# Block 1's conv input made in block 0, the sample's late part a block later, and the copies of u issued by SyncE

## What was changed

It does the following.

- Block 1's x tiles are loaded, scaled and transposed in block 0, behind weight chunk 12 and ahead of the memory's weights and of the memory itself. Their loads have more buffers (a fifth x buffer, two more `xh`).
- Block 1's `gb` and `ab` projections and its `glu` run in block 0, behind the sample's first three banks and ahead of `memory_kv`; block 1 starts with q.
- The sample's late part moves by one block: its five later banks and its group A to the end of block 1, its convolution and layernorm to block 2. Its u waits in a small buffer (`ub_s`), and its conv state is loaded by GpSimd at the end of block 0.
- GpSimd makes the sample's scale between the second and third store of block 0's u, and builds the conv taps ahead of the stores. `u_in` of block 0 is issued by SyncE.
- In the later blocks SyncE issues the store of u and its copies ahead of the stores of y.
- At the end of block 2 the first `gb` and `ab` of block 3 are placed ahead of the output projection, and their `glu` behind its first tile.
- At the blocks' ends VectorE does `bg * silu(za)` of j = 1 ahead of the layernorm elements and the rest of `conv_a` behind them; `za` 1 goes ahead of `weighted`; the last transposes of the next block's x go ahead of `za` 2.

```diff
-PREP = [("p", 0, t) for t in range(4)] + [("s", 0, 0), ("m", 0, 0), ("m", 0, 1)]
-PREP += [("p", b, t) for b in (1, 2, 3) for t in range(4)]
+PREP = [("p", 0, t) for t in range(4)] + [("s", 0, 0)] + [("p", 1, t) for t in range(4)] + [("m", 0, 0), ("m", 0, 1)]
+PREP += [("p", b, t) for b in (2, 3) for t in range(4)]
...
-NEXT = [PREP[7:11], PREP[11:15], PREP[15:19], []]
+NEXT = [[], PREP[11:15], PREP[15:19], []]
+
+SB = 1
...
# tensor_program, block 0 behind zb 2
                 if b == 0:
-                    transposes("m", 0, 1)
-                    for key, chunks in S_BANKS[:3]:
-                        project_s(key, chunks)
+                    for t in range(3):
+                        project_s(*S_BANKS[t])
+                        transposes("p", 1, t)
+
+                    project(1, "gb", 0, slice(0, 256))
+                    transposes("p", 1, 3)
+                    project(1, "ab", 0, slice(0, 256))
+                    project(1, "gb", 0, slice(256, 512))
+                    project(1, "ab", 0, slice(256, 512))
+                    for j in (1, 2):
+                        project(1, "gb", j)
+                        project(1, "ab", j)
+                        transposes("m", 0, j - 1)
                     memory_kv()
...
# tensor_program, the end of a block
-                if b == 0:
+                if b == SB:
                     for key, chunks in S_BANKS[3:]:
                         project_s(key, chunks)
+                if b == 2:
+
+                    project(3, "gb", 0)
+                    project(3, "ab", 0)
                 out_proj(b, (0, 1))
...
# vector_program, the front of block 0
                 if b == 0:
+                    scale_x("s", 0, 0)
+                    cast_w(9)
+                    copy_h("s", 0, 0)
                     cast_w(10)
-                    scale_x("s", 0, 0)
                     cast_w(11)
+                    cast_w(12)
+                    scale_x("p", 1, 0)
+                    scale_x("p", 1, 1)
+                    copy_h("p", 1, 0)
+                    scale_x("p", 1, 2)
+                    copy_h("p", 1, 1)
+                    scale_x("p", 1, 3)
+                    copy_h("p", 1, 2)
+                    copy_h("p", 1, 3)
+                    glu_s()
+                    cast_w(13)
+                    cast_w(14)
                     scale_x("m", 0, 0)
-                    cast_w(12)
-                    copy_h("s", 0, 0)
+                    cast_w(15)
+                    glu(1, 0)
...
# vector_program, the end of a block
                 conv_a_in(b, 1)
-                conv_a(b, 1)
+                gate_a_out(b, 1)
...
                 ln_elem(b)
+                conv_a(b, 1)
...
# pool_program
+            on.wait_ge(v_ht, 4)
+            for j in range(3):
+                taps(j)
...
                 if b == 0:
-                    for j in range(3):
-                        u_out(pool, on, 0, j)
-                        taps(j)
-                    pool.dma_start(out=ubuf_s, in_=scb[:, :, :], max_dma_last_dim=4096).then_inc(d_scb, 16)
-                    u_in(pool, on, 0)
-                    for k in PREP[4:7]:
+                    u_out(pool, on, 0, 0)
+                    u_out(pool, on, 0, 1)
+                    rsqrt_x(*PREP[4])
+                    u_out(pool, on, 0, 2)
+                    for k in PREP[5:9]:
                         rsqrt_x(*k)
 
                     on.wait_ge(*w_loaded(13))
-                    for i in range(3):
+                    load_wa(0)
+                    for k in PREP[9:11]:
+                        rsqrt_x(*k)
+                    for i in (1, 2):
                         load_wa(i)
...
# sync_program
             load_x("s", 0, 0)
+            for i in range(8, 13):
+                load_w(i)
+            for t in range(4):
+                load_x("p", 1, t)
+            for i in range(13, 17):
+                load_w(i)
             load_x("m", 0, 0)
             load_x("m", 0, 1)
-            for i in range(8, 17):
-                load_w(i)
+            u_in(sp, on, 0)
...
             for b in range(4):
                 if b:
-                    for t in range(4):
+                    if b == 3:
+                        store_y(b - 1, 0)
+                        load_res(S, 0)
+                    if b != 1:
+                        for j in range(3):
+                            u_out(sp, on, b, j)
+                    u_in(sp, on, b)
+
+                    for t in range(1 if b == 3 else 0, 4):
                         store_y(b - 1, t)
-                    if b == 3:
-                        load_res(S, 0)
-                    for j in range(3):
-                        u_out(sp, on, b, j)
-                    u_in(sp, on, b)
```

More of the change, by code:

```diff
@@ L13 @@
 EPS = 1e-6
+S = "s"
 NCORES = 8
@@ L231, in build_nc @@
         d_idf, d_gfin, d_cst, d_sca, d_scb, d_wout, d_zero = (sem("dma_" + n) for n in ("ident", "gfin", "cst", "sca", "scb", "wout", "zero"))
-        d_x = [sem("dma_x%d" % i) for i in range(4)]
+        d_x = [sem("dma_x%d" % i) for i in range(5)]
         d_wa = [sem("dma_wa%d" % i) for i in range(3)]
@@ L244, in build_nc, with x_home @@
         d_small = [sem("dma_small%d" % i) for i in range(5)]
+        def x_home(n):
+            return {2: 2, 3: 3, 7: 3, 8: 4}.get(n, n % 2)
         def x_tile(k):
             n = NP[k]
[L249 to L253, removed]
+            h = x_home(n)
+            return (x_first + [x_yq])[h], d_x[h], 16 * sum(1 for i in range(n + 1) if x_home(i) == h)
         def x_before(n):
-            return {4: 0, 5: 1, 6: 3, 7: 5, 8: 4}.get(n, n - 2)
+            same = [i for i in range(n) if x_home(i) == x_home(n)]
+            return same[-1] if same else None
         def x_res(k):
@@ L277, in xh_of @@
         def xh_of(n):
-            return yq[n - 2] if 2 <= n < 4 else xh[n % 2][:, :]
+            if n in (2, 3):
+                return yq[n - 2]
+            if n in (7, 8):
+                return p_t[:, n - 7, :]
+            return xh[n % 2][:, :]
         def xh_before(n):
-            return None if n < 4 else n - 4 if n < 6 else n - 2
+            return {4: 0, 5: 1, 6: 4, 9: 5, 10: 6}.get(n, n - 2 if n > 10 else None)
         def seqs(ap, w):
@@ L373, in u_in @@
         def u_in(e, on, b):
-            n = {0: 1, S: 1, 1: 2, 2: 3, 3: 4}[b]
             if b == S:
-                on.wait_ge(*full("out", 0, 3, 1))
+                on.wait_ge(*full("out", SB, 3, 1))
+            elif b == SB + 1:
+                on.wait_ge(*full("s_conv"))
             elif b:
                 on.wait_ge(*full("out", b - 1, 3, 1))
-            if b == 1:
-                on.wait_ge(*full("s_conv"))
-                on.wait_ge(d_uw0[2], 16)
             for j in range(3):
-                on.wait_ge((d_uw0 if b == 0 else d_uw)[j], 16 * n)
+                on.wait_ge(d_uw0[j], 16)
+                if b:
+                    on.wait_ge(d_uw[j], 16 * UW_N[b])
                 for t in range(4):
@@ L603, in tensor_program @@
                     project(b, "gb", 0, slice(0, 256))
+                    transposes("p", 0, 3)
                     project(b, "ab", 0, slice(0, 256))
@@ L621, in tensor_program @@
                 project(b, "q", 1)
-                if b == 1:
+                if b == SB + 1:
                     conv_s()
                 project(b, "zx", 0)
-                project(b, "zx", 1)
                 if b == 0:
                     transposes("s", 0, 0)
-                if b == 1:
+                project(b, "zx", 1)
+                if b == SB + 1:
                     ln_stats_s()
                 project(b, "zb", 0)
-                if b == 0:
-                    transposes("m", 0, 0)
                 project(b, "zb", 1)
-                if b == 1:
+                if b == SB + 1:
                     ln_spread_s()
@@ L661, in tensor_program @@
                     weighted_s(g0)
-                turn_p(b, 2)
+                if b in (1, 2):
+                    turn_p(b, 2)
                 project(b, "bg", 0)
+                if b in (0, 3):
+                    turn_p(b, 2)
                 ln_stats(b)
@@ L722, in tanh @@
             def tanh(b, j):
-                if b >= 1:
+                if b == 1:
+                    on.wait_ge(v_s, DVE_S["glu32"])
+                elif b:
                     on.wait_ge(v_cgv, by3(b - 1, 2))
-                if b == 1:
+                if b == SB + 1:
                     on.wait_ge(v_s, DVE_S["cgv"])
@@ L857, in conv_out_s @@
             def conv_out_s():
-                on.wait_ge(*full("o", 0, 1))
+                on.wait_ge(*full("o", SB, 1))
                 on.wait_ge(*full("s_conv"))
@@ L894, in scalar_program @@
                 for j in range(3):
-                    tanh(b, j)
+                    if b in (0, 2) or (b == 3 and j):
+                        tanh(b, j)
                     if b == 0 and j < 2:
@@ L899, in scalar_program @@
                     out_square(S, 0)
```

(79 more changed lines are left out.)

117 lines of the change are left out of this document (55 added, 62 removed).

## The program it belongs to

```python
h = rmsnorm(x, g_norm)                      # x: 2048 x 1024 (prompt), 128 x 1024 (sample) per core
bg, cg, v, za, ab, gb, zb, q, zx = split(h @ w_in)     # 384 columns each, q and zx 256
out_a = bg * dwconv3(cg * v) * silu(za)
u     = ab * sigmoid(gb)                    # conv input of group B
out_b = silu(layernorm(dwconv31(u))) * silu(zb)
out_x = cross_attn(q, k, v) * silu(zx)      # k, v = rmsnorm(mem) @ w_mem, 256 tokens, 4 heads
y     = rmsnorm(x + concat(out_a, out_b, out_x) @ w_out, g_final)
# the sample does the same with its own conv states and its own k and v from caches
```

## The kernel as it stood

| | before |
|---|---|
| time, median of 3 runs | 378.09 us (377.27 to 378.66) |
| profiled execution, its own time | 377.41 us |
| profiled execution, span of the slowest core (core 4) | 375.8 us |
| spans of the eight cores | 369.5 to 375.8 us |
| TensorE busy | 319.8 us (85%) |
| VectorE busy | 240.2 us (64%) |
| ScalarE busy | 163.0 us (43%) |
| GpSimd busy | 64.1 us (17%) |
| moved by DMA | 59.75 MB |
| waits of TensorE for scaled x ahead of transposes (`xh`), in all and the longest | 19.2 us, 10.5 us |
| waits of the output projection for out_a (L1071) | 3.5 us in 2 |

### One profiled run, no edit

The page is one execution under the profiler, slowest core; times in us unless marked ns, Lnnn a source line. Parts: engine busy times, 40 slices in busy tenths (PEclk is TensorE's granted clock), DMA queues, the critical chain, the costliest instruction groups (busy, mean ns, idle before and its releaser), DMA issues.

```text
span 375.8 us, 7265 instructions; the slowest of 8 cores (369.5 to 375.8 us)
## 1 busy us (share of the span) xinstructions
PE 319.8 (85%) x2365; PEld 162.8 (43%) x2400; DVE 240.2 (64%) x466; ACT 163.0 (43%) x350; POOL 64.1 (17%) x124
## 2 busy tenths in 40 slices
PE   0497277978998999999997999999979999989992
PEld 0363036434457445445453444445534444444440
DVE  0632274267999673279999732589996621688974
ACT  3554024298232234498252334793242323961331
POOL 3215870001210111001200221003002101001021
PEclk9999859889999999999999999999999999999998
DMA  6999999999959559696500278993001559600014
GB/s 182 281 329 308 260 255 209 166 207 208 143 119 231 166 118 320 142 247 213 135 35 0 105 144 185 221 292 62 0 3 56 183 143 241 222 3 0 2 54 169
DMA packets 26484, 59.75 MB, mean 159 GB/s; under 512 B 3280, under 2 KB 12128, under 8 KB 26432
## 3 DMA queue, kind: packets, MB, share of 16 engines
q1 hardware_dynamic: 19728, 46.07, 41.0%
q0 software_dynamic: 5856, 12.52, 20.6%
q10 hardware_dynamic: 864, 0.69, 0.7%
HBM read 57.38 MB, written 12.34 MB: 186 GB/s over the span
## 4 chain that ended last, share of the span: by engine, by line
PE 46%; DVE 23%; issue 13%; DMA 9%; ACT 3%; POOL 2%; SPq 1%; DVEq 1%; ACTq 1%; POOLq 0%
PE pb L417 23%; PE pb L505 12%; DMA stg<-w_in 7%; PE pb L430 3%; DVE acc L1062 3%; DVE hT L983 2%; DVE sza L1067 2%; DMA ud<-ubuf 2%; DVE p L1023 2%; DVE cb L1050 2%; DVE acc L1058 1%; DVE u L1101 1%; PE pb L517 1%; DVE yy L1095 1%; DVE u L1107 1%
## 5 line engine op out<-in xcount | busy, mean ns | idle before, releaser
L417 PE MATMUL pb<-hT,win 128*128 128x512 bf16 (+1 forms) x788 | 179.3, 381 | 6.6 <-DVE win L989 4.0
L417 PEld LDWEIGHTS pb<-hT,win 128*128 128x128 bf16 x816 | 78.9, 100 | 96.0 <-issue 13.9
L505 PE MATMUL pb<-wout,u 128*128 128x512 bf16 x249 | 56.6, 379 | 6.6 <-DVE u L1071 3.5
L816 ACT ACTIVATE yq<-stg 128x1024 bf16<-128x1024 f32 x17 | 18.0, 1057 | 57.8 <-DVE stg L1124 57.8
L505 PEld LDWEIGHTS pb<-wout,u 128*128 128x128 bf16 x256 | 24.7, 98 | 36.5 <-issue 9.4
L785 ACT ACTIVATE p<-pb,nmx 128x256 bf16<-128x256 f32 x64 | 30.0, 509 | 3.3 <-DVE nmx L1014 3.3
L1014 DVE TENSOR_REDUCE nmx<-pb 128x2 f32<-128x512 f32 x32 | 20.6, 685 | 14.7 <-PE pb L441 14.6
L1124 DVE TENSOR_TENSOR stg<-stg,pb 128x512 f32<-128x512 f32 x34 | 22.9, 684 | 11.2 <-PE pb L505 10.6
L1115 DVE SCALAR_TENSOR_TENSOR stg<-stg,rs,gfin 128x1024 f32<-128x1024 f32 (+1 forms) x18 | 21.9, 1223 | 10.8 <-POOL rs L1347 10.8
L404 PE MATMUL pb<-idb,xh 128*128 128x128 bf16 x136 | 12.1, 240 | 19.2 <-DVE xh L963 19.2
L1344 POOL TENSOR_SCALAR rs<-ss 128x1 f32<-128x1 f32 x17 | 5.0, 296 | 123.6 <-ACT yq L816 123.6
(11 more groups left out here) (147 smaller groups left out, 395.7 us busy)
## 6 DMA issues: line engine op xcount, KB each, us to landing
stg<-xp SPq DMA_DIRECT2D x16, 512.0 KB, 12.9
yp<-stg SPq DMA_DIRECT2D x15, 512.0 KB, 2.8
xpr<-xp SPq DMA_DIRECT2D x14, 512.0 KB, 9.0
stg<-w_in SPq DMA_DIRECT2D x13, 512.0 KB, 13.7
u<-ud SPq DMA_DIRECT2D x27, 135.0 KB, 4.6
win<-w_in POOLq DMA_DIRECT2D x3, 1024.0 KB, 27.8
stg<-w_mem SPq DMA_DIRECT2D x4, 512.0 KB, 11.8
wout<-w_out POOLq DMA_DIRECT2D x1, 2048.0 KB, 49.9
```

The lines of the kernel that those rows point to most:

```text
L417: i = pe.matmul(p[:, cols], lhsT=win[:, c, k, :], rhs=hT[b % 2][:, k, cols], start=(k == 0), stop=(k == 7))
L505: i = pe.matmul(banks[t, half][:], lhsT=o[:, k, t * 128:(t + 1) * 128], rhs=wout[:, k, half * 512:(half + 1) * 512], start=(k == 0), stop= ...
L816: act.activation(out=yq[2], in_=x_res((b, t))[0], func=AF.Square, accum_out=ss2[:, n % 4:n % 4 + 1]).then_inc(c_sq2, 1)
```

## On the chip

Change in run time: -2.7%.

The kernel after takes 368.72 us, the kernel before 378.38 us beside it. The ratio is 0.9727, with a 95% interval of 0.9664 to 0.9789: about 10 us faster. The median is over all four runs of the kernel after, one of which took 403.31 us with the cores of one die at a clock of 0.82 to 0.86; the ratio is over the other three. The forecast was 363.5 us with a range of 357 to 371.

The account below looks back on a forecast made before the run. TensorE sets the time, busy 319.8 of 375.8 us. Stall 7.9, clock 3.1 and 1.5, and block ends 3 sum to 15.5 us won; with about 1 us given back that leaves 363.5 us, range 357 to 371.

Parts of the forecast that it names:

- This stall should go: about 7.9 us: Before the sample's transposes, 41.5 to 49.43 us: scaling ahead of the third store removes TensorE's 7.92 us without work.
- Moved work counts once, what is won is idle time alone: Block 1's six projections (10.6 us) filling the gap, and the sample's late part, are moved work; only idle time is won.
- about 3.1 and 1.5 us less: Early stretch: TensorE's 12.03 us busy at clock 0.74 and 16.57 us at 0.91 shrink this much at full clock.
- The ends of blocks: Blocks 1 and 2: output projection waits 1.73 us each for VectorE; earlier gate product and block 3's projections save about 3 us.
- Give back about 1 us: Lost because 2 MB of block 1's x load before the memory's weights and VectorE handles four tiles between casts.
- The way to a slower kernel: Full DMA engines: 2 MB of x (8 us) delay memory's and copied-in weights, about 382 us; chance of slower 0.04.
- its terms for the first stretch: First 80 us: 7.9 us from the removed stall, 3.1 and 1.5 us from running at full clock.

## Afterwards

### Why the time came within the range, and which terms were wrong

The main cause of the measured gain (ratio 0.9727, about 10 us) is that 10.6 us of block 1's projections, the fill, now run in a stretch of block 0 in which TensorE would otherwise wait for loads. With the whole change except those projections the ratio to before was 1.0001 (0.9957 to 1.0046). With only the stall ahead of the sample's transposes removed in the kernel before (GpSimd's small scales made ahead of its copies of u) it was 1.0042 (1.0006 to 1.0078). Up to the first scores of block 0 TensorE is idle 29.2 us before, 31.1 us in the kernel without those projections and 19.4 us after, on the slowest core of each; the medians of the eight cores are 28.4, 28.5 and 18.2 us. What the projections would win with the stall left in place was not run, nor were most of the other rearrangements one by one, so their parts in the sum are readings of traces. From 20 to 100 us the DMA engines of the kernel after and of all six experiments are full, or nearly so (shares of 0.93 to 1.07 in windows of 20 us, but for one window of 0.64).

Point by point:

- "This stall should go: about 7.9 us" was the step that missed in its reason. The stall went, but removing it by itself is worth nothing. The trace of the kernel with only the stall removed shows the scores 7.5 us earlier, and then a wait of 7.63 us for the first copied-in weights; the cg projection that needs them starts at 77.66 us, and at 77.67 us in before. In before these weights were issued at 52.71 us and landed at 72.1, 5.5 us ahead of this use; with the stall removed they were issued at 49.37 us and landed at 77.5. On all eight cores they took 26.7 to 31.8 us instead of 18.6 to 24.1. So the limit is not one that stands in the trace of before: the load came later when the work ahead of it moved up. The forecast took the wait of before as won and did not ask what would happen to the loads behind it. Which traffic delays this load is open; block 1's first two x tiles were issued at 41.11 us instead of 50.85, ahead of it, and that was not tried alone. The timeline of TensorE in before has the use of these weights without a wait for the load:

```profile
73.09 0.40 PE L441 MATMUL pb<-KT,qT 64*128 64x256 bf16 x4 [0.62 <-ACT KT L824]
...
77.67 1.67 PE L417 MATMUL pb<-hT,win 128*128 128x512 bf16 x7 [0.16 <-issue]
```

- "Moved work counts once, what is won is idle time alone" is sound as bookkeeping: 9.9 us of idle time went from the stretch up to the first scores. But the forecast gave the fill no part in that. Without the fill the idle time is back in full, as a wait of 9.90 and 1.73 us for the memory's tiles.
- The clock, "about 3.1 and 1.5 us less": from 40 to 80 us the granted clock did rise, from 0.74 and 0.91 to 1.00. Up to the first scores TensorE is busy 7.9 us more (43.9 and 51.7 us), where 10.6 us of projections and 1.8 us of transposes were moved in, so about 4.5 us came from the clock. Over the whole kernel it gave nothing: the medians of the dies are 0.979 and 0.977 before, 0.979 and 0.978 after. New waits were followed by new drops. After the wait of 3.75 us for a copy of u, 32 matmuls of the convolution took 3.12 us, where 32 at full clock take 1.91. After waits of 1.64 and 1.65 us, 45 matmuls of the output projection took 11.56 us instead of 9.87. The Trainium skill, "TensorE: Matmul & The Clock Gate", Part 1, says that a gate holds TensorE's clock at 1.2 GHz when it has been idle and lets 2.4 GHz through when it has been busy. The traces agree: eight matmuls of 512 columns took 3.57 us at the lower level, after an idle time of 7.63 us, and 1.89 us at the higher one.
- The ends of blocks, "about 3 us": the waits for out_a moved instead of going. They were 3.5 us in two places before and are 3.3 us in two other places after. Block 1 alone won 5.0 us; there the sample's late banks now stand ahead of its output projection, which starts without a wait. That they are the reason was not tried alone. Blocks 2 and 3 gave back 3.6 us. Putting block 3's first projections ahead of block 2's output projection is no culprit: with them back behind it the ratio was 0.983 (0.9776 to 0.9884), and the waits there were 0.95 and 2.87 us instead of 2.33.
- "Give back about 1 us" was too small. Block 0 after its first scores gives back about 4.8 us. The last convolution there waits 3.75 us for copies of u, which SyncE issues behind the memory's tiles from 46.64 us on. With the copies issued ahead of these tiles that wait went, but TensorE then waited 15.3 us for the tiles (ratio 0.9918). With the 2 MB of wout held back until the copies had landed the wait stayed (4.22 us, ratio 0.9754). What makes the last copy take 28 us is open; the 3 MB of other copied-in weights, the first of them issued at 52.80 us beside it and the other two at 60.51, are a candidate that was not tried.
- The way to a slower kernel, 2 MB of x ahead of the memory's loads, is half right. These loads do delay the memory: without the fill TensorE waits 9.90 and 1.73 us for its tiles. The fill covers about that, so loading block 1's x early and running its projections early need each other.

The forecast of 363.5 us is 5.2 us below the measured 368.72. On the slowest cores its terms for the first stretch, 7.9 + 3.1 + 1.5 = 12.5 us, stand against 14.4 us won up to the first scores, with the fill and not the removed stall as the reason. Behind the first scores it expected 3 us won and 1 us given back, and 3.4 us were lost: 4.8 back in block 0, 5.0 won in block 1, 3.6 back in blocks 2 and 3. The two errors have opposite signs, so that the time came within the range is in part luck.

The change also holds a trap. Moving the copies of u from GpSimd to SyncE in the kernel before, together with the early scales, made it slower: ratio 1.0621 (1.0564 to 1.0679). Block 1's x was loaded behind them on SyncE, 13 us later, and TensorE stood still for 31.4 us. In the kernel after that x is loaded ahead of the copies.

### What to carry to other kernels

Before a wait is counted as time, look where the next loads land that the same engine needs, and allow for their landing to move: where the DMA engines are full, a removed wait can come back at the first use of a later load. Here that load had 5.5 us to spare in the trace of before and was still the limit once the wait was gone. In such a stretch the win is in work that needs no new load at that point, pulled in from behind. In this kernel a row of twelve small copies did harm ahead of each load that something waited for: ahead of the memory's tiles (15.3 us of waiting) and ahead of block 1's x (31.4 us).

### What the runs showed of the hardware

- Issuing a row of DMAs can cost much more than the same row elsewhere. Twelve copies of 135 KB held SyncE's sequencer for 8.14 us in the kernel after, 14.39 us issued ahead of the memory's tiles, and 20.04 us in the kernel before with the copies moved; GpSimd issued twelve in 4.41 + 1.09 + 1.09 us in before. The share of the DMA engines was 0.99 to 1.02 in all four stretches, and SyncE issued twelve such copies of a later block (at 214 us) in 6.21 us at a share of 1.08, so a full share alone does not make the issue slow. What does is open. The Trainium skill, "DMA: Bandwidth & Descriptors", "Issuing engines are not separate DMA queues", says that DMAs of all issuers run on the same 16 engines, and that the time to initiate one is "usually small relative to the DMA itself". For one copy the trace of after agrees (0.4 to 0.9 us to issue, 9.1 to 28.3 us to land); in the slowest row single issues took up to 5.19 us, and every load behind the row on SyncE started later.
- The time to land can depend on when a load is issued more than on its size. The 2 MB of wout took 39.8 us when issued at 62.5 us among the others, and 18.6 us when issued at 85 us. The first 1 MB of copied-in weights took 19.4 us in before and 28.2 us when issued 3.3 us earlier.
- A pause of about 1.7 us is not always followed by a lower clock. In before, 13 matmuls soon after such a wait at 202.67 us took 2.97 us, which is full clock. Behind the waits of 1.64 and 1.65 us in after 45 of them took 11.56 us; with the copies of u issued ahead of the memory's tiles the same 45 behind a wait of 1.65 us took 9.87 us.
